# State-space mixer: both output products on GpSimd, and half of the turned input kept in PSUM

### What is the reference?

```python
def causal_depthwise_conv(x, w, b):                 # 31 taps, 1024 channels
    ...

def s5_group(u, lam_re, lam_im, log_dt, b_re, b_im, c_re, c_im, d, glu_w):
    ...
    lam_bar = jnp.exp(lam * dt)
    ...
    bu = jnp.einsum("blgh,gph->blgp", uf.astype(jnp.complex64), b_bar)
    ...
    _, states = lax.associative_scan(combine, (a, bu), axis=1)   # s[t] = lam_bar * s[t-1] + bu[t]
    c = lax.complex(c_re.astype(F32), c_im.astype(F32))
    y = jnp.real(jnp.einsum("blgp,ghp->blgh", states, c))
    y = y + d.astype(F32).reshape(SSM_GROUPS, SSM_GROUP) * uf
    ...
```

### Which lines change?

GpSimd makes both output products in the first seven tiles, straight from the scans' `v`, which becomes double; in the last tile VectorE makes both. `p1` goes away: the cosine product of the input is written over `bu` in PSUM. The sums of pairs 0 and 1 are also written over `bu` and scanned from there; those of pairs 2 and 3 go to `bt` in SBUF. TensorE's inputs of the next tile are issued in two halves, pairs 2 and 3 once their sums are made, pairs 0 and 1 once these have been scanned, behind the fold. The buffer of `cos` and `sin` becomes threefold, and VectorE adds the skip term one tile later.

```diff
--- before.py
+++ after.py
@@ -2061,8 +2061,9 @@
 
     nc, ps = core.nc, core.ps
     s = {n: core.sem(f"mix_{n}") for n in ("glu", "first_diag", "diag", "conv", "gathered", "folded", "convolved", "bu", "turned",
-                                           "rotated", "scanned", "out_c", "out_s", "y", "skip")}
-    trig_landed = [core.sem(f"mix_trig_landed{n}") for n in range(2)]
+                                           "rotated", "scanned", "out", "y", "skip")}
+    TURNS = 3
+    trig_landed = [core.sem(f"mix_trig_landed{n}") for n in range(TURNS)]
     pad = CONV31 - 1
     FOUR, HALF_P = 4, P // 2
     halves = [slice(a * HALF_P, (a + 1) * HALF_P) for a in range(2)]
@@ -2071,27 +2072,28 @@
         c = sb("c", [P, HT, pad + T])
         diag, unit = sb("diag", [P, 2, CONV31, HALF_P]), sb("unit", [P, HALF_P])
         both = sb("both", [P, 2, T])
-        trig = sb("trig", [P, 2, FOUR, 2, T])
-        p1, p2, bt, v = (sb(n, [P, FOUR, 2, T]) for n in ("p1", "p2", "bt", "v"))
+        trig = sb("trig", [P, TURNS, FOUR, 2, T])
+        p2, bt = (sb(n, [P, FOUR, 2, T]) for n in ("p2", "bt"))
+        v = sb("v", [P, 2, FOUR, 2, T])
         oc, os = sb("oc", [P, FOUR, 2, T]), sb("os", [P, FOUR, 2, T])
-        sin = lambda f: spread(trig[:, f % 2, :, 0, :], 2, 2)
-        cos = lambda f: spread(trig[:, f % 2, :, 1, :], 2, 2)
+        sin = lambda f: spread(trig[:, f % TURNS, :, 0, :], 2, 2)
+        cos = lambda f: spread(trig[:, f % TURNS, :, 1, :], 2, 2)
         with nc.Block() as block:
             @block.sync
             def _(sp):
                 for f in range(HT):
-                    if f >= 2:
-                        sp.wait_ge(s["out_c"], f - 1)
-                        sp.wait_ge(s["out_s"], f - 1)
-                    sp.dma_start(trig[:, f % 2], core.trig_saved[f]).then_inc(trig_landed[f % 2], 16)
+                    if f >= TURNS:
+                        sp.wait_ge(s["out"], 2 * (f - TURNS + 1))
+                    sp.dma_start(trig[:, f % TURNS], core.trig_saved[f]).then_inc(trig_landed[f % TURNS], 16)
 
             @block.gpsimd
             def _(pool):
-                for f in range(HT):
-                    pool.wait_ge(s["out_c"], f + 1)
+                for f in range(HT - 1):
+                    pool.wait_ge(s["scanned"], 2 * f + 2)
                     if f:
                         pool.wait_ge(s["y"], f)
-                    pool.tensor_tensor(os[:], v[:], sin(f), ALU.mult).then_inc(s["out_s"], 1)
+                    pool.tensor_tensor(os[:], v[:, f % 2], sin(f), ALU.mult).then_inc(s["out"], 1)
+                    pool.tensor_tensor(oc[:], v[:, f % 2], cos(f), ALU.mult).then_inc(s["out"], 1)
 
             @block.scalar
             def _(act):
@@ -2120,11 +2122,11 @@
 
             @block.tensor
             def _(pe):
-                def inputs(f):
+                def inputs(f, first):
                     if f:
-                        pe.wait_ge(s["turned"], f)
+                        pe.wait_ge(*((s["rotated"], 2 * f - 1) if first else (s["scanned"], 2 * f - 1)))
                     for part in range(2):
-                        for q in range(FOUR):
+                        for q in range(first, first + 2):
                             rows = slice(32 * q, 32 * q + 32)
                             mm = pe.matmul(ps[:, q, part * T:(part + 1) * T],
                                            s5.b[rows, f, part].rearrange("p g e -> p (g e)"),
@@ -2134,10 +2136,13 @@
                 def outputs(f):
                     if f:
                         pe.wait_ge(s["skip"], f)
-                    pe.wait_ge(s["out_c"], f + 1)
-                    pe.wait_ge(s["out_s"], f + 1)
-
-                    terms = ((0, oc, 0), (2, os, 1), (1, os, 0), (1, oc, 1))
+                    if f < HT - 1:
+                        pe.wait_ge(s["out"], 2 * f + 2)
+                    else:
+                        pe.wait_ge(s["first_diag"], 4)
+
+                    by_cos, by_sin = (oc, os) if f < HT - 1 else (p2, bt)
+                    terms = ((0, by_cos, 0), (2, by_sin, 1), (1, by_sin, 0), (1, by_cos, 1))
                     for m, (part, src, half) in enumerate(terms):
                         for q in range(FOUR):
                             mm = pe.matmul(ps[32 * q:32 * q + 32, 4, 0:T], s5.c[:, part, FOUR * f + q, :],
@@ -2166,12 +2171,15 @@
                         mm = pe.matmul(ps[out, 7, 0:T], unit[:], both[:, a, :], start=True, stop=True)
                     mm.then_inc(s["folded"], 1)
 
-                inputs(0)
+                inputs(0, 2)
+                inputs(0, 0)
                 for f in range(HT):
                     taps(f)
                     if f + 1 < HT:
-                        inputs(f + 1)
+                        inputs(f + 1, 2)
                     fold(f)
+                    if f + 1 < HT:
+                        inputs(f + 1, 0)
                     if f:
                         outputs(f - 1)
                 outputs(HT - 1)
@@ -2193,25 +2201,32 @@
                                   ALU.mult).then_inc(s["first_diag"], 1)
                 bu = ps[:, 0:FOUR, :].rearrange("p q (a t) -> p q a t", a=2)
                 for f in range(HT):
-                    dve.wait_ge(s["bu"], f + 1)
-                    dve.wait_ge(trig_landed[f % 2], 16 * (f // 2 + 1))
-                    dve.tensor_tensor(p1[:], bu, cos(f), ALU.mult)
-                    dve.tensor_tensor(p2[:], bu, sin(f), ALU.mult).then_inc(s["turned"], 1)
+                    dve.wait_ge(s["bu"], 2 * f + 2)
+                    dve.wait_ge(trig_landed[f % TURNS], 16 * (f // TURNS + 1))
+                    dve.tensor_tensor(p2[:], bu, sin(f), ALU.mult)
+                    dve.tensor_tensor(bu, bu, cos(f), ALU.mult).then_inc(s["turned"], 1)
                     dve.wait_ge(s["turned"], f + 1)
-                    dve.tensor_tensor(bt[:, :, 0, :], p1[:, :, 0, :], p2[:, :, 1, :], ALU.add)
-                    dve.tensor_tensor(bt[:, :, 1, :], p1[:, :, 1, :], p2[:, :, 0, :], ALU.subtract).then_inc(s["rotated"], 1)
-                    dve.wait_ge(s["rotated"], f + 1)
-                    if f:
-                        dve.wait_ge(s["out_s"], f)
+                    dve.tensor_tensor(bt[:, 2:, 0, :], bu[:, 2:, 0, :], p2[:, 2:, 1, :], ALU.add)
+                    dve.tensor_tensor(bt[:, 2:, 1, :], bu[:, 2:, 1, :], p2[:, 2:, 0, :], ALU.subtract).then_inc(s["rotated"], 1)
+                    dve.tensor_tensor(bu[:, 0:2, 0, :], bu[:, 0:2, 0, :], p2[:, 0:2, 1, :], ALU.add)
+                    dve.tensor_tensor(bu[:, 0:2, 1, :], bu[:, 0:2, 1, :], p2[:, 0:2, 0, :], ALU.subtract).then_inc(s["rotated"], 1)
+                    if f >= 2:
+                        skip(f - 2)
+                        dve.wait_ge(s["out"], 2 * f - 2)
+                    dve.wait_ge(s["rotated"], 2 * f + 2)
                     for q in range(FOUR):
                         rate = s5.r[:, FOUR * f + q:FOUR * f + q + 1].broadcast_to([P, T])
+                        turned = bu if q < 2 else bt
                         for a in range(2):
-                            ins = dve.tensor_tensor_scan(v[:, q, a, :], rate, bt[:, q, a, :], 0.0, ALU.mult, ALU.add)
+                            ins = dve.tensor_tensor_scan(v[:, f % 2, q, a, :], rate, turned[:, q, a, :], 0.0, ALU.mult, ALU.add)
+                        if q == 1:
+                            ins.then_inc(s["scanned"], 1)
                     ins.then_inc(s["scanned"], 1)
-                    dve.wait_ge(s["scanned"], f + 1)
-                    if f:
-                        skip(f - 1)
-                    dve.tensor_tensor(oc[:], v[:], cos(f), ALU.mult).then_inc(s["out_c"], 1)
+                f = HT - 1
+                dve.wait_ge(s["scanned"], 2 * HT)
+                dve.tensor_tensor(p2[:], v[:, f % 2], cos(f), ALU.mult).then_inc(s["first_diag"], 1)
+                dve.tensor_tensor(bt[:], v[:, f % 2], sin(f), ALU.mult).then_inc(s["first_diag"], 1)
+                skip(HT - 2)
                 skip(HT - 1)
```

### What did one profiled run look like?

The page is one execution under the profiler, slowest core; times in us unless marked ns, Lnnn a source line. Parts: engine busy times, 40 slices in busy tenths (PEclk is TensorE's granted clock), DMA queues, the critical chain, the costliest instruction groups (busy, mean ns, idle before and its releaser), DMA issues. The chain is left out here.

```text
span 4100.9 us, 66412 instructions
## 1 busy us (share of the span) xinstructions
PE 3809.6 (93%) x22156; PEld 3150.1 (77%) x22156; DVE 2775.6 (68%) x5248; ACT 2085.3 (51%) x3899; POOL 223.1 (5%) x281
## 2 busy tenths in 40 slices
PE   7899997889999998986899998999979999999998
PEld 1567765768888887854788787888768888888887
DVE  3554346778886667796865565788686676666667
ACT  1443333456665554574454444555585555555554
POOL 4011100000000000021100000000000000000000
PEclk9999998989999999998999998999999999999999
DMA  9787660346676664521555444666517766666655
GB/s 356 289 297 252 251 218 1 119 151 215 214 213 191 188 187 149 176 94 52 167 178 179 154 144 141 217 207 212 163 36 222 222 207 189 189 187 189 189 185 162
DMA packets 204817, 753.75 MB, mean 184 GB/s; under 512 B 23859, under 2 KB 23892, under 8 KB 202708
## 3 DMA queue, kind: packets, MB, share of 16 engines
q1 hardware_dynamic: 176020, 647.07, 49.7%
q0 software_dynamic: 27168, 98.93, 6.6%
q10 hardware_dynamic: 1440, 5.24, 0.3%
HBM read 725.99 MB, written 25.17 MB: 183 GB/s over the span
## 5 line engine op out<-in xcount | busy, mean ns | idle before, releaser
L207 DVE TENSOR_TENSOR weights_lo<-ring,weights_hi 128x512 fp32r<-128x512 f32 x2240 | 1526.5, 696 | 958.7 <-ACT weights_hi L200 947.1
L200 ACT ACTIVATE weights_hi<-ring 128x512 fp32r<-128x512 f32 x2240 | 1399.0, 631 | 1391.1 <-PE ps L982 1330.3
L982 PE MATMUL ps<-expert_parts,weights_hi 128*128 128x512 f32 x4224 | 1459.6, 394 | 12.5 <-DVE expert_parts L940 7.3
L982 PE MATMUL ps<-expert_parts,weights_lo 128*128 128x256 f32 x4224 | 1141.2, 280 | 0.0
L982 PEld LDWEIGHTS ps<-expert_parts,weights_hi 128*128 128x128 f32 x4224 | 778.8, 189 | 174.7 <-issue 15.1
L982 PEld LDWEIGHTS ps<-expert_parts,weights_lo 128*128 128x128 f32 x4224 | 797.0, 189 | 21.5
L982 PE MATMUL ps<-mlp_parts,weights_hi 128*128 128x512 f32 x1024 | 354.2, 394 | 16.7 <-PEq L740 15.8
L982 PE MATMUL ps<-hidden,weights_hi 128*128 128x512 f32 x1024 | 351.5, 392 | 0.6 <-DVE weights_lo L207 0.6
L982 PE MATMUL ps<-mlp_parts,weights_lo 128*128 128x256 f32 x1024 | 277.1, 281 | 0.0
L982 PE MATMUL ps<-hidden,weights_lo 128*128 128x256 f32 x1024 | 275.9, 280 | 0.0
L982 PE MATMUL ps<-h_parts,weights_hi 128*128 128x512 f32 x704 | 267.1, 407 | 8.0 <-PEq L607 8.0
(11 more groups left out here) (483 smaller groups left out, 4944.2 us busy)
## 6 DMA issues: line engine op xcount, KB each, us to landing
ring<-in_w_mlp SPq DMA_DIRECT2D x256, 512.0 KB, 3.6
ring<-in_w_u SPq DMA_DIRECT2D x256, 512.0 KB, 4.2
ring<-in_w_v_tab SPq DMA_DIRECT2D x256, 512.0 KB, 3.7
ada_ring<-in_w_ada POOLq DMA_DIRECT2D x124, 512.0 KB, 6.1
ring<-in_w_mix SPq DMA_DIRECT2D x88, 512.0 KB, 5.2
ring<-in_w_out SPq DMA_DIRECT2D x64, 512.0 KB, 3.7
ada_ring<-in_w_ada SPq DMA_DIRECT2D x48, 512.0 KB, 7.0
ring<-in_w_in SPq DMA_DIRECT2D x48, 512.0 KB, 4.2
```

What stands on the lines that cost most here:

```text
L200: act.activation(core.hi[:, g % SLOTS], core.ring[:, slot, at:at + QUARTER], ACT.Copy).then_inc(core.rounded, 1)
L207: dve.tensor_tensor(core.lo[:, g % SLOTS], core.ring[:, slot, at:at + QUARTER], core.hi[:, g % SLOTS].bitcast(F32), ALU.subtract).then_inc ...
L982: mm = pe.matmul(out, part[:, g % SLOTS, k, :], moving, start=at == 0 and part is core.hi, stop=last and part is core.hi)
```

### How fast was the old version?

| | |
|---|---|
| time before, median of 3 runs | 4105.94 us (4096.61 to 4108.35) |
| profiled execution | 4102.64 us, span 4100.9 us |
| PE (TensorE matmul) busy | 3809.6 us, 93% of the span |
| DVE (VectorE) busy | 2775.6 us, 68% |
| ACT (ScalarE) busy | 2085.3 us, 51% |
| POOL (GpSimd) busy | 223.1 us, 5% |

### Did it help?

New time over old: 0.9968, so close to no change.

The changed kernel took 4089.53 us (median of 20 runs, 4080.01 to 4100.5) where the kernel before took 4102.56 us (20 runs, 4096.61 to 4110.74): a ratio of 0.9968, 95% interval 0.9962 to 0.9974, or 13.0 us less (10.7 to 15.6), 0.32%. The profiled execution took 4093.21 us with a span of 4091.4 us.

A forecast was written before the change was run, and what follows sets the result against it. VectorE was taken to bound the stage: 13 us saved over seven tiles, 2.2 us more in the last, some 1 us lost to TensorE's order, in sum 14 us (0.34%) off 4106 us: 4092 us, between 4083 and 4102.

The forecast's parts named there:

- VectorE runs without a gap and loses 2.20 us a tile: VectorE in the stage: 14.33 us a tile without a gap, of which the removed cosine product's place is 2.20 us.
- Four half sums and PSUM reads cost 0.3 us more: VectorE, each tile: two rotations become four of half size and half the scans read PSUM, together 0.3 us extra.
- 12.5 us a tile, since ScalarE needs 12.31 us from gather to gather of the convolution with nothing to wait for: Tile time: 12.4 us on VectorE, taken as 12.5 with ScalarE's 12.31 us close; saves 1.85 us a tile, 13 over seven.
- GpSimd's 9.1 us fit beside instructions that read PSUM as one operand: GpSimd, each tile: two products of about 4.5 us fit, mostly beside VectorE instructions reading PSUM, without slowing them.
- Some 1 us lost to TensorE's order: TensorE in the stage: its order, with waits for the scans ahead of its last inputs, may lose some 1 us.
- The last tile brings 2.2 us: End of the stage: VectorE makes the last sine product in about 2.3 us where GpSimd took 4.49, saving 2.2 us.
- The way to the slower side: both engines slow each other, SBUF scans included, 15 us a tile and 4110 us: Stage tiles: VectorE and GpSimd slow each other, 15 us a tile, about 4110 us; slower by over 0.3% given 0.03.

### Why was the prediction right, and what each step measured?

The forecast was 4092 us, 14 us or 0.34% faster, between 4083 and 4102. The measured change was 13.0 us (10.7 to 15.6), with a median of 4089.53 us, 0.32%.

**Main cause.** In the convolution and state-space stage VectorE is the bound, and the change takes one product of 2.2 us a tile off it. The time from tile to tile fell from 14.33 to 12.0-12.2 us in most tiles (seven steps together from 100.6 to 86.3 us), and the stage from 129.1 to 113.1 us. Putting the product back on VectorE, with all else of the new structure and a second buffer for the output products so that VectorE's product does not wait for TensorE, gave 14.30 us a tile and a stage of 126.4 us, where the same two-buffer kernel with the product on GpSimd took 111.2 us: 15.2 us for seven products, 2.2 us each. The kernel with the product back took 0.9987 of the time before (0.9978 to 0.9997), the changed one 0.9968 (0.9962 to 0.9974).

**It pays in full only together with the scans from PSUM.** With two buffers and both products on GpSimd but all scans from SBUF the stage took 122.9 us: of the 15.2 us 3.5 are left, and the other 11.7 hang on where half the sums lie. That their place costs nothing while VectorE keeps the product is taken from the tile times, 14.33 us with all sums in SBUF (the kernel before) and 14.30 us with half of them in PSUM. With one buffer, as in the change, putting all scans back on SBUF made the stage 140.6 us and the kernel 0.33% slower than before (ratio 1.0033, 1.0021 to 1.0045).

Step by step:

- *VectorE runs without a gap and loses 2.20 us a tile.* Right.
- *Four half sums and PSUM reads cost 0.3 us more.* Too high: four sums take 2.40 us where two took 2.41, and four scans from PSUM have the same median as from SBUF (661 and 660 ns).
- *12.5 us a tile, since ScalarE needs 12.31 us from gather to gather of the convolution with nothing to wait for.* Misread and mis-sized. Those 12.31 us held a wait of 1.06 us for TensorE's fold; in the changed kernel this wait was 0.75 us and the loop ran at 11.99 us. It is now level with VectorE's 12.0, so a further cut on VectorE alone would bring little; that was not tried.
- *GpSimd's 9.1 us fit beside instructions that read PSUM as one operand.* Right in size (4.55 + 4.54 us), and tight in place. In most tiles GpSimd starts 0.7 to 0.9 us behind VectorE's first product, as TensorE's outputs release it, and ends within 0.35 us after the SBUF scans have begun. In the third tile it started 3.2 us behind, and held the scans for 2.5 us: 14.45 us for that tile. With two buffers for the output products GpSimd no longer waited, no scan was held, and that tile took 13.08 us.
- *Some 1 us lost to TensorE's order.* Mis-sized, and TensorE's order is at most a part of it: about 2.4 us were lost in that one tile, of which two buffers gave back 1.4. TensorE's outputs came late there after a wait of 2.13 us for ScalarE's gather and ran for 3.23 us at a granted clock of 0.57, close to its lower level of 1.2 GHz, where 1.93 us at 1.00 (2.4 GHz) is usual.
- *The last tile brings 2.2 us.* With the last sine product back on GpSimd the end of the stage took 2.04 us longer. The change itself gained only 1.7 us from the last cosine product on (10.80 to 9.13 us): the postponed skip term, 0.4 us, now stands between VectorE's products and TensorE's outputs, and the outputs took 3.64 us at a granted clock of 0.50 (1.2 GHz, after TensorE had stood idle for 5.2 us), against 3.25 us at 0.58 before.
- *The way to the slower side: both engines slow each other, SBUF scans included, 15 us a tile and 4110 us.* The mechanism is real; in the changed kernel it cost 2.5 us in one tile and under 0.3 us in any other. With one buffer and all scans from SBUF a tile took 16 to 17 us and the kernel 4117.6 us, more than was feared, because the held scans also delayed TensorE's inputs, its outputs, and with these GpSimd's next product. The Trainium skill, SBUF — State Buffer, section SBUF: two separate sides, says that a VectorE instruction with two SBUF inputs and a GpSimd instruction that reads SBUF contend for one exclusive port pair, held for the whole instruction. The traces agree: a scan from SBUF took 3156 ns where 660 is usual and ended 0.55 us after GpSimd's product, while scans from PSUM beside GpSimd took at most 687 ns.

**What stays open.** The stage gained 16.0 us, the kernel 13.0 (10.7 to 15.6). In the two profiles the difference is 9.5 us, since the changed kernel's profiled execution, 4093.21 us, was 3.7 us slower than its median: its part ahead of the stage took 1.3 us longer and its part behind 5.2 us (2214.6 us before, 2219.8 after), though the code of both is the same. Four of the 5 us arose in the first 180 us behind the stage, where the granted clock was 0.90 of full speed before and 0.87 after. Windows of both kernels (us, busy us of PE, PEld, DVE, ACT and POOL, granted clock, DMA share, GB/s):

```profile
1886.27:2063.67 177.40, 136.58 (x706) 116.21 (x706) 135.21 (x220) 89.44 (x148) 16.99 (x5) 0.90 0.40 131
```

```profile
1871.58:2052.98 181.40, 141.09 (x706) 119.88 (x707) 134.78 (x220) 89.80 (x148) 16.76 (x5) 0.87 0.40 128
```

Over all profiled kernels with the new code the part behind took 2213.4 to 2219.8 us, and the part ahead 1752.0 to 1758.5 us (1757.2 before). There is one profile of each, so whether the change itself causes the lower clock or it varies by chance is not settled. A loss of 5 us in every execution fits badly with the kernel that had the product back on VectorE: its stage was 2.7 us shorter than before, its part behind took 2218.4 us in the profile, and yet it gained 1 to 9 us over ten executions. The forecast came so close partly by luck: it had the stage's gain 2 us too low, and no term for the 3 us by which the kernel gained less than the stage.

### What carries over to other kernels?

When VectorE bounds a stage and GpSimd is free, count an instruction moved to GpSimd at its place on VectorE (2.2 us here), but only if what VectorE does meanwhile reads at most one operand from SBUF; here most of the gain was held back otherwise (3.5 of 15.2 us were left). Lay out the tile so that the instructions with two SBUF operands come when GpSimd is done, and look at what GpSimd itself waits for: a second output buffer that frees it from waiting for TensorE shortened the stage by another 1.9 us in the trace. When an experiment puts an instruction back, look first whether the new order makes it wait for something it did not wait for before: here that was 2.5 to 3.5 us a tile, more than the effect in question.

### What was unexpected of the hardware?

- The hold is complete while it lasts: a held scan ends about 0.55 us after GpSimd's product, most of the length of a scan. Beside GpSimd's product a scan from PSUM took at most 687 ns and one from SBUF up to 3156 ns (changed kernel), and 4945 ns with all sums in SBUF.
- It goes the other way too: where GpSimd's cosine product started while a scan from SBUF ran, it took 4.89 to 4.92 us instead of 4.51 to 4.52 (all sums in SBUF, one buffer).
- A scan of 256 elements takes as much of VectorE as a sum of 512: eight scans last 4.77 us and four sums 2.40. The Trainium skill, DVE: opcode table, instruction layouts, handler registers and perf-mode slots, section 6. Datapath and trigger behaviour, says that the built-in scan runs at half throughput; the trace agrees.
